# Cross attention of a tile beside the query and output products of other tiles, with per-head output norms and natural channel order

## The diff under test

The logits, softmax and attended values of one token tile are issued between the query and output products of others, by a new list `cross_products` and in matching orders on ACT and DVE. The norms of the recurrence's outputs are taken head by head (`output_norms`), those of heads 0 to 2 within the next head's levels; seven of the sixteen gating steps (`gated`) move into the last head's levels, and the first two logits of the sparse attention go ahead of the transposes `oaT`. The scaled copies of the tokens for `hxT` and `hfT` go: the raw rows are transposed, and the token's norm is applied to the query product, the router's product and the rows that are sent to the experts. The memory is transposed raw in the same way, and its norm is applied to its keys and values. All weights, the router's and the experts' too, are read in the order (k p), rows of a partition no longer adjoining; the gains of the channels are therefore read by eight small transfers and turned by one transpose at the start. The memory's transfer is issued first.

```diff
+def cross_products():
+    def pair(name, t):
+        return [(name, 2 * t), (name, 2 * t + 1)]
+    def halves(name, t):
+        return [(name, t, 0), (name, t, 1)]
+    out = [("qx", 0)] + halves("hxT", T - 1) + [("qx", 1), ("qxT", 0)] + pair("lx", 0) + [("qx", 2), ("qxT", 1)]
+    out += pair("pxT", 0) + pair("lx", 1) + [("px", 0), ("qx", 3), ("qxT", 2)]
+    out += pair("pxT", 1) + pair("lx", 2) + [("px", 1)] + halves("xx", 0) + [("qxT", 3)]
+    out += pair("pxT", 2) + pair("lx", 3) + [("px", 2)] + halves("xx", 1) + halves("hfT", 0)
+    out += pair("pxT", 3) + halves("xx", 2) + [("px", 3)] + halves("hfT", 1) + halves("xx", 3)
+    return out + halves("hfT", 2) + halves("hfT", 3) + [("rt",), ("rank",)]
...
+            in_v = w_in.rearrange("l (k p) n -> l p k n", p=P)
...
+            gu_v = w_gu.rearrange("l g e (k p) f -> (l g e) p k f", p=P)
...
+            pe.wait_ge(ident_in, 16)
+            pe.wait_ge(gains_in, DEPTH * 4 * 16)
+            nc.tensor.transpose(banks[BANKS - 1][:, 0:P], GAIN_ROWS, idn).then_inc(gains_turned, 1)
...
-                pe.wait_ge(mem_scaled, L * M + M)
+                        transposes((key, t, n), [source[:, t, (4 * n + k) * P:(4 * n + k + 1) * P] for k in range(4)])
+                pe.wait_ge(mem_in, L * 16 + 16)
                 for j in range(K // 2):
-                    transposes(("mT", j), [MN[m][:, k, :] for k in (2 * j, 2 * j + 1) for m in range(M)])
+                    transposes(("mT", j), [MEMX[:, m, k * P:(k + 1) * P] for k in (2 * j, 2 * j + 1) for m in range(M)])
...
-                    transposes(("oaT", t), [O[:, t, h * P:(h + 1) * P] for h in range(HEADS)])
...
                 logits(1)
+                for t in range(T):
+                    pe.wait_ge(sem["og_ready"], t + 1)
+                    transposes(("oaT", t), [O[:, t, h * P:(h + 1) * P] for h in range(HEADS)])
...
-                        norm_transposes("hxT", t - 1, T, XNX)
+                        emptied(pe, sem, "xo", t - 1, 1)
+                        row_transposes("hxT", t - 1, X)
...
+                def ffn_transposes(t):
+                    emptied(pe, sem, "xx", t, 1)
+                    row_transposes("hfT", t, X)
+                queries_x(0)
+                emptied(pe, sem, "xo", T - 1, 1)
+                row_transposes("hxT", T - 1, X)
...
+                queries_x(1)
+                qx_transposes(0)
                 logits_x(0)
                 logits_x(1)
-                for m in range(2 * T):
-                    pe.wait_ge(sem["probs_x"], m + 1)
-                    transposes(("pxT", m), [PR[:, m % 2, s * P:(s + 1) * P] for s in range(4)])
-                    if m + 2 < 2 * T:
-                        logits_x(m + 2)
-                    if m and m % 2 == 0:
-                        attend_x(m // 2 - 1)
-                    if m >= 3:
-                        project_x(m - 3)
-                attend_x(T - 1)
-                for t in range(3):
-                    project_x(2 * T - 3 + t)
-                    norm_transposes("hfT", t, 2 * T)
+                queries_x(2)
+                qx_transposes(1)
+                for t in range(T):
+                    probs_transposed(2 * t)
+                    probs_transposed(2 * t + 1)
+                    if t + 1 < T:
+                        logits_x(2 * t + 2)
+                        logits_x(2 * t + 3)
+                    if t == T - 1:
+                        project_x(2 * t - 2)
+                        project_x(2 * t - 1)
+                    attend_x(t)
+                    if t == 0:
+                        queries_x(3)
+                        used()
+                        qx_transposes(2)
+                    elif t < T - 1:
+                        project_x(2 * t - 2)
+                        project_x(2 * t - 1)
+                        if t == 1:
+                            qx_transposes(3)
+                        else:
+                            ffn_transposes(0)
+                ffn_transposes(1)
+                project_x(2 * T - 2)
+                project_x(2 * T - 1)
+                at = PRODUCTS.index(("rt",))
+                emptied(pe, sem, *PRODUCTS[at - BANKS])
+                router(0)
+                router(1)
                 pe.wait_ge(sem["product"], PRODUCTS.index(("xx", T - 1, 1)) + 1)
                 pe.sem_inc(w_used, 1)
-                at = PRODUCTS.index(("rt",))
-                emptied(pe, sem, *PRODUCTS[at - BANKS])
-                for t in range(T):
-                    if t == T - 1:
-                        norm_transposes("hfT", t, 2 * T)
-                        open_bank("rt")
-                    emptied(pe, sem, "hfT", t, 1)
-                    last = group(banks[at % BANKS][:, t * N_ROUTE:(t + 1) * N_ROUTE],
-                                 [(HT[:, k, t * P:(t + 1) * P], wr_sb[:, k, :]) for k in range(K)])
-                close(last)
+                ffn_transposes(2)
+                ffn_transposes(3)
+                router(2)
+                open_bank("rt")
+                close(router(3))
...
+            act.dma_start(MEMX, mem.rearrange("b (m p) d -> p (b m) d", p=P)).then_inc(mem_in, 16)
+            act.preload_act_table_set("natural_log_exp_and_others")
...
+            act.dma_start(masks_in, masks).then_inc(masks_loaded, 16)
+            act.dma_start(X, x.rearrange("b (t p) d -> p (b t) d", p=P)).then_inc(x_loaded, 16)
             own0.need()
-            def scale_memory():
-                for m in range(M):
-                    nc.scalar.activation(MN[m], MEMX[:, m, :].rearrange("p (d k) -> p k d", k=K), ACT.Copy,
-                                         scale=rn_m[:, m:m + 1]).then_inc(mem_scaled, 1)
-            scale_memory()
...
+                    head_tile("kx", m, m, rn_m[:, m:m + 1])
...
+                def output_norms(h):
+                    for t in range(T):
+                        squares(O[:, t, h * P:(h + 1) * P], SCALE, ss_o[:, t, h:h + 1], JUNK[:, 0:P])
+                    reciprocal_norm(ss_o[:, :, h], rn_o[:, :, h], "rn_o")
...
+                        if h and n == 1:
+                            act.wait_ge(sem["act_emptied"], EMPTIED["act"].index(("o", h - 1)) + 1)
+                            output_norms(h - 1)
...
-                for t in range(T):
-                    if t >= 2:
-                        act.wait_ge(sem["og_ready"], t - 1)
-                    head_norms(O[:, t, :], t % 2, "rn_o")
+                output_norms(HEADS - 1)
...
+                exponentials(0)
...
+                def ffn_rows(t):
                     emptied(act, sem, "xx", t, 1)
-                    norm_tile(t)
+                    norm_ffn(t)
+                    act.wait_ge(sem["rn_x"], 2 * T + t + 1)
+                    nc.scalar.activation(XN[:, t, :], X[:, t, :], ACT.Identity, scale=rn_x[:, t:t + 1])\
+                        .then_inc(sem["rows_scaled"], 1)
+                queries_x(0)
+                queries_x(1)
+                queries_transposed(0)
+                exponentials_x(0)
+                exponentials_x(1)
+                queries_x(2)
+                queries_transposed(1)
+                exponentials_x(2)
+                exponentials_x(3)
+                attended_x(0)
+                queries_x(3)
+                queries_transposed(2)
+                exponentials_x(4)
+                exponentials_x(5)
+                attended_x(1)
+                queries_transposed(3)
+                exponentials_x(6)
+                exponentials_x(7)
+                attended_x(2)
+                ffn_rows(0)
+                attended_x(3)
+                for t in LATER:
+                    ffn_rows(t)
...
+            nc.gpsimd.memset(GAIN_ROWS, 0.0).then_inc(gains_clear, 1)
+            pool.wait_ge(gains_clear, 1)
+            gain_v = colparams.rearrange("l (k j) n -> l k j n", k=K)
+            for l in range(DEPTH):
+                for g in range(4):
+                    at = (l * 4 + g) * K
+                    pool.dma_start(GAIN_ROWS[at:at + K, :].rearrange("k (j n) -> k j n", n=K),
+                                   gain_v[l, :, :, g * K:(g + 1) * K]).then_inc(gains_in, 16)
...
+            dve.wait_ge(gains_turned, 1)
+            dve.wait_ge(cols_in, 16)
+            nc.vector.tensor_copy(cols_all[:, :, 0:4 * K], banks[BANKS - 1][:, 0:DEPTH * 4 * K]
+                                  .rearrange("p (l n) -> p l n", l=DEPTH)).then_inc(gains_ready, 1)
...
+                def gated(t, h):
+                    dve.wait_ge(sem["rn_o"], h + 1)
+                    dve.wait_ge(sem["g_ready"], t + 1)
+                    s = slice(h * P, (h + 1) * P)
+                    ins = nc.vector.scalar_tensor_tensor(O[:, t, s], O[:, t, s], rn_o[:, t, h:h + 1], G[:, t, s],
+                                                         ALU.mult, ALU.mult)
+                    if h == HEADS - 1:
+                        ins.then_inc(sem["og_ready"], 1)
+                    else:
```

(142 more changed lines are left out.)

102 lines of the change are left out of this document (36 added, 66 removed).

## The program it belongs to

```python
def memory_cross_attention(h, m, w_q, w_k, w_v, w_o, qn_gain, kn_gain):
    q = rms_norm((h @ w_q).reshape(bsz, seq, X_HEADS, X_DH), qn_gain)   # 4 heads x 128
    k = rms_norm((m @ w_k).reshape(bsz, n_mem, X_HEADS, X_DH), kn_gain)
    v = (m @ w_v).reshape(bsz, n_mem, X_HEADS, X_DH)
    logits = jnp.einsum('bshd,bmhd->bhsm', q, k).astype(jnp.float32) * (X_DH ** -0.5)
    p = jax.nn.softmax(logits, axis=-1)
    o = jnp.einsum('bhsm,bmhd->bshd', p.astype(v.dtype), v).reshape(bsz, seq, X_WIDTH)
    return o @ w_o

for l in range(2):
    h = rms_norm(x, norm_mix[l])
    u = h @ w_in[l]
    o_a = hgrn2_mixer(...)   # ends with rms_norm(o, gnorm_gain) * silu(g) in each of 4 heads
    o_b = dsa_mixer(...)     # sparse attention, 4 heads x 128
    x = x + jnp.concatenate([o_a, o_b], axis=-1) @ w_out[l]
    h = rms_norm(x, norm_x[l])
    m = rms_norm(mem, norm_mem[l])
    x = x + memory_cross_attention(h, m, x_wq[l], x_wk[l], x_wv[l], x_wo[l], x_qnorm[l], x_knorm[l])
    h = rms_norm(x, norm_ffn[l])
    x = x + hierarchical_moe(h, w_rg[l], b_rg[l], w_re[l], b_re[l], w_gu[l], w_dn[l])
```

## Baseline

| what | value |
|---|---|
| time, median of 3 runs | 1562.5 us (1560.84 to 1562.64) |
| the profiled execution: time, span | 1560.77 us, 1559.2 us |
| PE busy | 1366.1 us (88%) |
| DVE, ACT, POOL busy | 727.3, 483.1, 142.0 us |
| mean granted TensorE clock | 0.943 |
| 540 to 550 us (last transposes and products of the router, layer 1) | PE busy 9.12 us, granted clock 0.78 |
| weight loads of 2048 KB, us from issue to landing | 9.9 (`w_gu`), 8.1 (`w_in`), 8.7 (`x_wk`) |

### Profiler output for the unedited kernel

The page is one execution under the profiler, slowest core; times in us unless marked ns, Lnnn a source line. Parts: engine busy times, 40 slices in busy tenths (PEclk is TensorE's granted clock), DMA queues, the critical chain, the costliest instruction groups (busy, mean ns, idle before and its releaser), DMA issues.

```text
span 1559.2 us, 15240 instructions
## 1 busy us (share of the span) xinstructions
PE 1366.1 (88%) x4736; PEld 742.6 (48%) x4737; DVE 727.3 (47%) x1610; ACT 483.1 (31%) x1281; POOL 142.0 (9%) x182
## 2 busy tenths in 40 slices
PE   3999999997997929999889999999799895699992
PEld 2544545564544614444345444455565454344441
DVE  2253698976533431111134539889574145111112
ACT  5434623445223210111143345344531322011110
POOL 0100002220000020000020000122100001110002
PEclk9999999997998959999989999999799997799996
DMA  8681310004112154899662130100401303588865
GB/s 304 222 358 54 108 55 1 1 1 162 54 54 108 50 193 185 349 395 354 256 238 85 54 108 3 51 1 1 162 1 66 143 8 112 198 349 339 345 272 188
DMA packets 56823, 233.52 MB, mean 150 GB/s; under 512 B 6192, under 2 KB 9008, under 8 KB 51888
## 3 DMA queue, kind: packets, MB, share of 16 engines
q1 hardware_dynamic: 37056, 160.82, 27.0%
q0 software_dynamic: 18048, 67.12, 11.1%
q10 hardware_dynamic: 1648, 4.71, 0.8%
HBM read 188.59 MB, written 44.04 MB: 149 GB/s over the span
## 4 chain that ended last, share of the span: by engine, by line
PE 60%; issue 29%; DVE 4%; ACT 3%; DMA 2%; POOL 2%; SPq 0%; POOLq 0%; DVEq 0%; ACTq 0%
PE bank L600 41%; PE bank L746 5%; PE bank L765 4%; PE bank L713 3%; PE bank L636 2%; PE bank L957 2%; PE bank L607 1%; PE bank L710 1%; POOL expert_tokens L1396 1%; DVE AR L1694 1%; DMA expert_tokens<-XC,slots 1%; POOL AR L1387 1%; DVE CB L1677 1%; DVE CB L1685 0%; DMA XC<-expert_tokens 0%
## 5 line engine op out<-in xcount | busy, mean ns | idle before, releaser
L600 PE MATMUL bank<-ring,HT 128*128 128x512 f32 (+1 forms) x1184 | 505.6, 581 | 11.2 <-DVE QT L1977 4.0
L600 PEld LDWEIGHTS bank<-ring,HT 128*128 128x128 f32 x1184 | 221.4, 191 | 258.2 <-issue 240.0
L1968 DVE TENSOR_TENSOR QT<-KT,bank 128x256 f32<-128x256 f32 x32 | 13.5, 421 | 235.0 <-ACT KT L1316 235.0
L600 PE MATMUL bank<-ring,XC 128*128 128x512 f32 x256 | 120.0, 609 | 0.9 <-issue 0.9
L600 PE MATMUL bank<-AR,QT 128*128 128x512 f32 x256 | 115.6, 594 | 1.6 <-DVE QT L1977 1.0
L1316 ACT ACTIVATE KT<-bank 128x256 f32<-128x256 f32 x32 | 12.3, 385 | 259.1 <-PE bank L600 259.1
L746 PE MATMUL bank<-HT,ring 128*128 128x512 f32 x192 | 92.6, 605 | 0.0
L957 PE MATMUL bank<-idn,XC 128*128 128x128 f32 x256 | 35.0, 282 | 45.8 <-DMA XC<-expert_tokens 45.8
L1324 ACT ACTIVATE HT<-bank 128x512 f32<-128x512 f32 x64 | 38.2, 597 | 105.6 <-PE bank L600 105.6
L600 PEld LDWEIGHTS bank<-AR,QT 128*128 128x128 f32 x256 | 46.1, 190 | 49.6 <-issue 48.1
L600 PEld LDWEIGHTS bank<-ring,XC 128*128 128x128 f32 x256 | 47.0, 196 | 45.4 <-issue 45.4
(11 more groups left out here) (273 smaller groups left out, 2025.6 us busy)
## 6 DMA issues: line engine op xcount, KB each, us to landing
ring<-in_w_gu SPq DMA_DIRECT2D x32, 2048.0 KB, 9.9
AR<-in_w_dn SPq DMA_DIRECT2D x32, 1024.0 KB, 13.0
ring<-in_w_in SPq DMA_DIRECT2D x12, 2048.0 KB, 8.1
XC<-expert_tokens POOLq DMA_DIRECT2D x32, 512.0 KB, 8.3
expert_outputs<-HT POOLq DMA_DIRECT2D x32, 512.0 KB, 7.2
expert_tokens<-SC POOLq DMA_DIRECT2D x6, 2048.0 KB, 22.7
ring<-in_w_out SPq DMA_DIRECT2D x4, 2048.0 KB, 8.2
ring<-in_x_wk SPq DMA_DIRECT2D x2, 2048.0 KB, 8.7
```

Of the source, the lines that this page charges most:

```text
L600: last = nc.tensor.matmul(bank, a, b, start=n == 0, stop=n == len(pairs) - 1)
```

## Expected

TensorE, busy 88% of the span, was taken to bound the kernel, its idle time and low clock being winnable. 9 (start) + 12 (output norms) + 12 (cross attention and router) - 1 (added work) = 32 us, so 1530 us, range 1518 to 1544.

## On the chip

New time over old: 0.9833, so faster.

The changed kernel takes 1534.0 us (median of 4 runs, 1532.63 to 1535.03), the kernel before 1561.7 us on the same chip. The ratio is 0.9833, with a 95% interval of 0.9819 to 0.9848: 1.7% faster. The profiled execution took 1534.87 us, with a span of 1533.3 us against 1559.2 us.

What follows compares the result with a forecast made beforehand.

Steps and rivals of the forecast that it cites:

- an earlier start: Kernel start: first key product at about 19 us instead of 27.86, worth 9 us once.
- less waiting for the recurrence's output norms: Behind the recurrence: first probabilities transposed about 6 us earlier, worth 12 us in two layers.
- The interleaving of the cross attention: Cross attention: a 7.03 us query product covers a tile's softmax; 4 us back a layer, mostly clock.
- three shorter stalls: Cross attention: the wait of about 3.19 us for a tile's query norm stays, now once a product.
- The router: Router's last transposes: they no longer wait for scaled rows, worth 2 us a layer.
- The strongest way to a slower kernel: Experts: reordered weights land late, 32 loads each holding PE 2 us; 64 us, about 1595 us; slower by over 0.2%: 0.04.
- The norms and gating beside the levels: Recurrence's levels, where PE is slowest: the added norms and gating should cost a microsecond or two.

## Afterwards

### Why the prediction was right in its time, and where its steps failed

The forecast was 1530 us with a range of 1518 to 1544, and the kernel took 1534.0 us. It named three gains: an earlier start, less waiting for the recurrence's output norms, and a shorter cross attention and router.

- **The main cause.** The largest part of the gain comes from TensorE waiting less for the output norms behind the recurrence. That stretch fell from 65.63 to 59.14 us in layer 1 and from 66.21 to 59.10 us in layer 2, 13.6 us of the 25.9 us that the span lost; of the 6.49 us in layer 1, 4.64 us were idle time and the rest clock, 0.94 for 0.87. With the norms, the gating and the order of the first sparse logits put back the kernel took 1542.4 us against 1534.0, with 12.8 us more in the stretch itself, while the cross attention behind it came out 6.5 us shorter at a higher clock. With the cross order and the router's order put back as well it took 1556.8 us. The forecast had 12 us here, from first probabilities that are transposed about 6 us earlier; they come 7.6 us behind the recurrence where it was 13.8. So this step holds. Norms, gating and logits were not tried apart. The start gave another 7.6 us and the router 6.0.
- **The interleaving of the cross attention.** The forecast had 4 us a layer, mostly clock, from query products that cover the softmax. This step failed. The stretch took 120.61 us against 120.25 in layer 1 and 120.60 against 120.89 in layer 2, and with the old order put back alone the kernel took 1534.9 us. The softmax was covered, as forecast. The forecast also had three shorter stalls for a tile's query norm. Three stalls came, of 3.19, 2.31 and 1.82 us in layer 1, but not for that norm, which no longer holds TensorE; they are for ACT's copy of the transposed queries. With 8.9 us of idle time before and 7.6 after, and the clock at 0.50 behind the first stall (453 to 457 us) and 0.68 behind the second (468.5 to 472 us), nothing was left over.
- **Why the interleaving gave nothing.** In the changed kernel ACT took the copy and norms of the next query product, 2.8 us, ahead of the 0.67 us copy of transposed queries that the logits wait for. DVE did likewise with the transposed probabilities. With both orders turned, and PE's order left alone, the kernel took 1515.6 us: the wait fell from 14.6 to 1.6 us, and the clock of the cross attention rose from 0.94 to 1.00. ACT's order and DVE's were not tried apart, nor was the turned order tried with the old order of the products. The Trainium skill (TensorE: Matmul & The Clock Gate, "Architectural detail: the array is 16× 32×32, not 1× 128×128") calls the queues of ACT and DVE strictly first in, first out; ACT's timeline agrees: the transposes that the copy reads were over at 450.1 us, and the copy began at 452.54 us, behind norms that began at 449.73 us.
- **The router.** The forecast had 2 us a layer, because the last transposes no longer wait for scaled rows. It is 3.0 us, for another reason. Before, 48 products of 20 columns ran in a row, and the transposes and products behind them came at half clock. With that order put back and the rows left raw the router's stretch took 12.85 us instead of 9.26, and the kernel 1537.5 us. So the step was 1 us a layer too small and its mechanism wrong. What the new order gives differs from kernel to kernel: the stretch took 9.26 us with a clock of 1.00 in three kernels, and 10.6 to 10.7 us at 0.82 to 0.84 in two others, whose cross attention is ordered another way. What decides that no run shows.
- **The start.** The forecast put the first key product at 19 us from 27.86, and it came at 21.32 us. With the faster clock of that product the start is worth 7.6 us, not 9. The forecast named ACT's rotary sines on this path and left out that they wait for DVE's angles. ACT began them at 21.54 us before, behind the memory's norm, two table loads and the two copies, and at 15.01 us after, when the angles were there; from the sines to the first key product it is 6.3 us both times. The angles ended near 15 us, since the constants that they begin with landed at 7.98 us, no earlier than the 7.45 us of before. ACT itself was free at 8.9 us and waited 6.15 us. So the copies of the memory, 4.2 us, which the forecast counted, fit into that wait: put back on ACT, they left the kernel at 1535.2 us. Two more savings stand at the same point: ACT's squares of the memory begin at 6.06 us instead of 11.98, by the earlier transfer and a table loaded ahead of it, and two later table loads are gone (2.6 us). By an estimate from the two traces each of these, too, fits into the 6.15 us and could be put back alone at no cost; together with the copies they are 12.7 us, and the wait for the angles left 6.5 us of that to win. Only the copies were tried. In the kernels of the experiments, all with this start, the stretch up to the end of layer 1's recurrence took 343.9 to 347.0 us, so a microsecond or two of the 7.6 is the single execution's.
- **The experts' weights.** The strongest way to a slower kernel was late weights in rows of 2 KB. They do land later, 12.4 us against 9.9, where the forecast had no cost. From the router to the next layer's start it is 233.22 us against 231.89, and 251.19 against 250.07 at the end: 2.5 us, not 64. Nor do the traces show that these 2.5 us are the weights'. Neither names a wait of TensorE for a load of weights. In layer 1 the busy time of the stretch grew by 0.93 us, and over both layers the waits for the gathered tokens and for the routing's ranks grew by half a microsecond each. The cause stays open.
- **The norms and gating beside the levels** cost nothing that shows: the recurrence's waits on DVE are 10.2 us in eight waits before and after.

The sum came near because the misses partly cancelled: 8 us too much in the cross attention and 1.4 at the start, against 2 too little at the router and 1.6 at the norms; 2.5 us went behind the router, the levels cost nothing where 1 us was set aside, and 1.15 us came in layer 2 up to the end of its recurrence. That the total lies so near is luck: the part for which the change is named gave nothing.

### What to carry to other kernels

When work of one tile is moved between products of others, look at the order on every engine that serves it; here it had to be turned on ACT and DVE too. Follow the one short copy that releases the busy engine, and look at what its engine does first. A price taken out of one stretch of the trace can differ from that of the single run, as the clock behind it falls differently: the norms cost 12.8 us in their own stretch and 8.4 us in the whole. Undoing several parts at once cost 22.8 us against 12.7 us for the sum of the single runs. And before a part of a change is called the winner, look at what else stands at the same point: at the start, three savings lay behind one wait for another engine.

### What was not expected of the hardware

TensorE's clock fell to half in the midst of work. In a run of 48 products of 20 columns, recorded as busy without a gap, the granted clock went from 1.00 to 0.50, and 16 such products then took 3.57 us, where 32 had taken 3.75 us in the new order. It is not the length of the run alone: behind runs of 32 the clock stayed at 1.00 in three kernels and fell to 0.50 in two. A stretch with the same instructions and the same 7.62 us of idle time took 117.3 or 120.6 us, at clocks of 0.99 and 0.96, in one kernel both within one execution. No run shows what decides between the two.
